# Loading x in rows behind the first modulation block, and turning and scaling it on TensorE with diagonal matrices

## The chip, the cores and the metric

The kernel runs on the 8 cores of one Trainium2 chip. The time is the device time of the slowest core, in microseconds (us). The cores don't talk to each other: each computes 128 rows of the output, and all hold the same program.

## The reference

One decoder layer on x (1024 tokens by 1024 columns, float32): a mixer (sparse attention beside a Mamba-2 scan) and an MLP. What matters for this change is how its first input is made and who reads it:

```
mod = c_act @ ada_w + ada_b                      # c_act = silu(c); six vectors of 1024
h = rms_norm(x, norm_g[0]) * (1 + sc_m) + sh_m   # rms_norm: x * rsqrt(mean(x*x, -1) + EPS) * g
proj = h @ w_in                                  # q, kv_lat, q_idx, k_idx, w_idx, z, xbc, dt, gates
```

All that follows (index scores, top-k, attention, convolution, scan, gates, MLP) reads slices of `proj`.

## The kernel before, in words

Each core needs h of all tokens up to its own 128 (the tokens of core c are padded in front with zeros to 1024), turned: 8 column tiles k of 128 features on the partitions by 1024 tokens. `x_t[:, k, :]` is x in that form, turned on the host. h is held as a sum of two parts that TensorE takes at its fast rate, `h_hi` (rounded, ScalarE) and `h_lo` (the rest, VectorE).

The stage at issue has no loop over layers and is written out by hand, engine by engine; each engine runs its own list in order and waits on semaphores.

- **SyncE** issues every DMA from one queue, in program order: the row c, the 8 tiles of x_t, small vectors, then `ada0[k]`, 8 blocks of 1 MB with the weights of the shift and the scale of column tile k, and, after the first of them, the narrow projection weights `small_raw` (1.4 MB).
- **Mean squares.** ScalarE squares each x_t tile (`x_sq`, L1022), TensorE sums over partitions with a column of ones, and a short chain over ScalarE, TensorE and VectorE makes the reciprocal root and spreads it as `rms` over all partitions (L1024 to L1034).
- **Modulation.** `ada_dot(k, part)` (L1289) is one VectorE pass over 128 by 1024 elements that multiplies a block with `c_row` (silu of c, spread) and sums: one column of `mod0`. Two of them and a small `make_gain` (L1295) give shift and gain of one column tile.
- **The column loop.** Per k VectorE scales x by gain and rms (L1316), ScalarE adds the shift and rounds (`h_hi`, L1063), VectorE makes `h_lo` (L1320), and GpSimd zeroes the last three tokens of every tile that lies before the sequence (`ends`, L648; its semaphore is `h_split`). The two dots of a later k stand between these steps.
- **Small projections.** TensorE (`small`, drawn in traces as L682, the one line of `mm`) takes each column tile as it comes: 8 token tiles by 3 products of 360 columns. When the last k is done, ScalarE and VectorE normalise the results, and with the first two token tiles read (`small_read`) the long convolution product `("U", 0)` starts. From there to the end TensorE is busy nearly all the time.
- GpSimd splits the first two convolution weights (`xw_low`, L612) and adds up `h_own` (L654) behind the ends.

PSUM has 8 banks; `two(b)` is a pair of them.

## Time and profile before

| | us |
|---|---|
| two timed runs | 691.24 and 763.52 (median 727.38) |
| the profiled execution, device time | 693.9 |
| its span, slowest core (core 5) | 691.9 |
| spans of all cores | 680.5 to 691.9 |
| TensorE busy on core 5 | 644.5 |
| VectorE busy | 516.0 |
| ScalarE busy | 374.9 |
| GpSimd busy | 154.6 |

The run of 763.52 was disturbed (the profiled one and that of 691.24 agree within 0.4%), and nothing below is measured against it. The profile is of core 5. Its times count from the start of the span; the device time is 2.0 us longer than the span. The granted clock reads 1.00 from the start, although the first TensorE passes over 512 columns start 0.85 us apart and later ones 0.43 us: before its first fall in a trace the reading says nothing.

### The profile page before, as it was taken

How to read it: one execution, taken by the hardware profiler on the slowest of the kernel's cores; microseconds unless marked ns; L12 is line 12 of the kernel's file. 1: busy time of each engine (PE TensorE's matmuls, PEld its weight loads, DVE VectorE, ACT ScalarE, POOL GpSimd, SP SyncE). 2: the span in 40 equal slices, each digit the busy share in tenths (PEclk: the TensorE clock that was granted, in tenths of full speed). 3: DMA queues.
4: the chain of work that ended last, by engine and by line, in shares of the span. 5: the costliest groups of instructions: out<-in, count | busy, mean ns of one | idle time of the engine just before them, and what ended most of it. 6: DMA issues, size and time to landing. Idle time of an engine off the chain costs nothing.

```text
span 691.9 us, 8228 instructions; the slowest of 8 cores (680.5 to 691.9 us)
## 1 busy us (share of the span) xinstructions
PE 644.5 (93%) x3082; PEld 517.8 (75%) x3082; DVE 516.0 (75%) x642; ACT 374.9 (54%) x448; POOL 154.6 (22%) x84
## 2 busy tenths in 40 slices
PE   8768799999989999999999988998999998899996
PEld 1367677888767888788777877786788885688885
DVE  0399657669688686787569788688886568799996
ACT  5423453554471454534251567586565565688884
POOL 0122521146662558427420100000010000000000
PEclk9769999999999999999899999999999999999999
DMA  8994312133553135314430389487364499499991
GB/s 241 332 322 135 91 31 91 31 92 91 165 173 119 62 121 183 126 58 148 130 148 1 103 250 330 142 300 244 121 212 159 147 305 373 155 306 341 326 341 74
DMA packets 32448, 123.17 MB, mean 178 GB/s; under 512 B 3605, under 2 KB 3861, under 8 KB 31002
## 3 DMA queue, kind: packets, MB, share of 16 engines
q1 hardware_dynamic: 32410, 122.67, 54.0%
q8 instruction: 24, 0.39, 0.2%
q14 instruction: 14, 0.11, 0.1%
HBM read 122.13 MB, written 0.52 MB: 177 GB/s over the span
## 4 chain that ended last, share of the span: by engine, by line
PE 66%; DVE 17%; DMA 5%; ACT 5%; issue 3%; POOL 2%; SPq 1%; DVEq 0%; ACTq 0%; POOLq 0%
PE ps L682 63%; DMA ada<-ada 3%; DVE ada L1289 3%; DVE conv L1383 1%; DVE part_lo L592 1%; DVE h_lo L1320 1%; DVE x_t L1316 1%; POOL ada_sum L623 1%; PE ps L844 1%; DMA ring<-w_units 1%; ACT part_hi L1058 1%; PE ps L927 1%; DVE low_extra L592 1%; DVE score L1359 1%; DVE conv L1385 1%
## 5 line engine op out<-in xcount | busy, mean ns | idle before, releaser
L1058 ACT CAST part_hi<-ring 128x1024 fp32r<-128x1024 f32 x136 | 140.8, 1050 | 34.8 <-PE ps L682 32.9
L682 PE MATMUL ps<-h_hi,xw_hi 128*128 128x512 f32 (+1 forms) x352 | 137.4, 390 | 3.2 <-DVE dt L1347 2.9
L682 PE MATMUL ps<-h_lo,xw_hi 128*128 128x512 f32 (+1 forms) x352 | 135.2, 384 | 0.0
L682 PE MATMUL ps<-h_hi,xw_lo 128*128 128x512 f32 (+1 forms) x352 | 108.9, 383 | 0.0
L1383 DVE SCALAR_TENSOR_TENSOR conv<-ps,vec_sb,conv 128x1023 f32<-128x1023 f32 (+2 forms) x48 | 54.0, 1126 | 52.5 <-ACT conv L1120 51.7
L592 DVE TENSOR_TENSOR part_lo<-ring,part_hi 128x1024 fp32r<-128x1024 f32 x68 | 81.6, 1221 | 14.9 <-ACT part_hi L1058 13.2
L592 DVE TENSOR_TENSOR low_extra<-ring,part_hi 128x1024 fp32r<-128x1024 f32 x68 | 80.9, 1220 | 7.2 <-ACT part_hi L1058 6.4
L612 POOL TENSOR_TENSOR xw_lo<-xw_raw,xw_hi 128x1024 fp32r<-128x1024 f32 x24 | 57.3, 2387 | 109.7 <-ACT xw_hi L1042 109.7
L682 PEld LDWEIGHTS ps<-h_hi,xw_hi 128*128 128x128 f32 x352 | 67.1, 191 | 15.6 <-issue 3.1
L682 PEld LDWEIGHTS ps<-h_hi,xw_lo 128*128 128x128 f32 x352 | 67.3, 191 | 13.2
L623 POOL TENSOR_TENSOR ada_sum<-ada_sum,ada_in_t 128x1024 f32<-128x1024 f32 x28 | 67.0, 2393 | 44.6 <-ACT ada_in_t L1048 42.5
L682 PEld LDWEIGHTS ps<-h_lo,xw_hi 128*128 128x128 f32 x352 | 67.2, 191 | 12.0
L1120 ACT ACTIVATE conv<-ps,vec_sb 128x1024 f32<-128x1024 f32 (+1 forms) x24 | 23.7, 988 | 78.7 <-PE ps L682 78.7
L1096 ACT ACTIVATE conv<-conv,vec_sb 128x1024 f32<-128x1024 f32 x16 | 18.4, 1152 | 43.5 <-DVE conv L1385 43.5
L1357 DVE MAX8 top<-score 128x8 f32<-128x1024 f32 x32 | 39.2, 1225 | 0.8
L1289 DVE CUSTOM_DVE_ANT_0 ada<-ada,c_row_sb,vec_sb 128x1024 f32<-128x1024 f32 x16 | 21.2, 1331 | 24.3 <-DMA ada<-ada 24.3
L1359 DVE MATCH_REPLACE8 score<-top,score 128x1024 f32<-128x1024 f32 x32 | 38.7, 1209 | 0.0
L682 PE MATMUL ps<-part_hi,own_hi 128*128 128x512 f32 x80 | 33.0, 413 | 2.3 <-DVE low_extra L592 2.3
L682 PE MATMUL ps<-small_hi,h_hi 128*128 128x360 f32 x64 | 22.9, 357 | 12.5 <-POOL h_lo L648 12.3
L1048 ACT ACTIVATE ada_in_t<-ada_in_t,c_act 128x1024 f32<-128x1024 f32 x28 | 30.9, 1138 | 4.5 <-DMA ada_in_t<-ada_rest 4.4
L682 PE MATMUL ps<-part_hi,own_lo 128*128 128x512 f32 x80 | 32.2, 403 | 0.0
L675 POOL TENSOR_TENSOR y_t_lo<-y_tm,y_t_hi 128x512 fp32r<-128x512 f32 x4 | 5.4, 1357 | 116.2 <-ACT y_t_hi L1187 116.2
(290 smaller groups left out, 1325.7 us busy)
## 6 DMA issues: line engine op xcount, KB each, us to landing
ring<-w_units SPq DMA_DIRECT2D x140, 512.0 KB, 7.3
ada_in_t<-ada_rest SPq DMA_DIRECT2D x32, 512.0 KB, 4.1
xw_raw<-w_conv SPq DMA_DIRECT2D x24, 512.0 KB, 4.9
ada<-ada SPq DMA_DIRECT2D x8, 1024.0 KB, 28.1
x_t<-xt SPq DMA_DIRECT2D x8, 512.0 KB, 9.6
small_raw<-w_small SPq DMA_DIRECT2D x1, 1440.0 KB, 19.5
w_uk_sb<-w_uk_t SPq DMA_DIRECT2D x1, 1024.0 KB, 8.9
w_uv_sb<-w_uv_r SPq DMA_DIRECT2D x1, 1024.0 KB, 7.5
```

Of the source, the lines that this page charges most:

```text
L592: engine.tensor_tensor(part_lo[s][:, :, :], ring_of(n)[:, :, :], part_hi[s][:, :, :].bitcast(F32), ALU.subtract).then_inc(unit_low[low_sid ...
L612: nc.gpsimd.tensor_tensor(xw_lo[s][:, :, :], xw_raw[s][:, :, :], xw_hi[s][:, :, :].bitcast(F32), ALU.subtract).then_inc(xw_split, 1)
L623: nc.gpsimd.tensor_tensor(ada_sum[b][:, :], ada_sum[b][:, :], ada_in_t[i % 2][:, :], ALU.add).then_inc(ada_added, 1)
L682: return nc.tensor.matmul(o, a, b, start=start, stop=stop)
L1048: nc.scalar.activation(t if k else ada_sum[b][:, :], t, ACT.Copy, scale=c_act[:, k:k + 1]).then_inc(ada_scaled, 1)
L1058: nc.scalar.copy(part_hi[n % PARTS][:, :, :], ring_of(n)[:, :, :]).then_inc(unit_rounded, 1)
L1096: nc.scalar.activation(dst, src, ACT.Silu, bias=bias).then_inc(silu_done, 1)
L1120: nc.scalar.activation(o, src, ACT.Copy, scale=vec[:, V_CW + TAPS * i + TAPS - 1:V_CW + TAPS * (i + 1)]).then_inc(tap_done, 1)
L1289: V.add(ve.tensor_tensor_reduce(out=ada0[k][:, part, :], in0=ada0[k][:, part, :], in1=c_row[:, :], scale=1.0, scalar=ada_bias[:, c], op0=A ...
L1357: ve.max(top8[:, :], score[:, :]).then_inc(topk_step, 1)
L1359: ve.match_replace(score[:, :], top8[:, :], score[:, :], TAKEN).then_inc(topk_step, 1)
L1383: V.link(ve.scalar_tensor_tensor(o, src, w, o, ALU.mult, ALU.add))
```

## The change

x is no longer turned on the host. It is loaded in rows (`x_tm`, token tiles t of 128 tokens by 1024 features), behind the identity matrix, the vectors and `ada0[0]`. For each token tile ScalarE squares and sums in one instruction and takes the root, VectorE takes the reciprocal and multiplies the identity by it, which gives a diagonal matrix `turn_diag[:, t]`, and TensorE multiplies each 128 by 128 block of the tile by that diagonal (`turn_scaled`), which turns and scales it at once, into PSUM. The blocks of columns k = 0 to 3 are made as the token tiles come, those of k = 4 to 7 after them, as PSUM banks come free (`XN_BANK`, copies `xn_copy` on ScalarE and two on VectorE). h in full precision (`h_full`) is then one ScalarE instruction with gain and shift as its operands, and `h_hi` a second one; `h_lo` is a plain subtraction on VectorE. The ends and the whole of `small_lo` move from GpSimd to VectorE, the two dots of the first column stand among the diagonals, the loads of `small_raw` and the splits of it are cut in pieces, and the first column takes its token tiles in the order `FIRST_TILES`, by bank.

```diff
+XN_BANK = (0, 1, 2, 3, 1, 2, 3, 0)
+FIRST_TILES = (6, 7, 2, 3, 4, 5, 0, 1)
...
+        def tiles_of(a):
+            return a.rearrange("p (t q) -> p t q", q=P)
+        def xn(k):
+            return h_full[:, k, :] if k < 4 else x_tm[:, :, (k - 4) * P:(k - 3) * P]
...
             sp.dma_start(c_in[:, :], d_c_row).then_inc(c_row_in, 16)
+            sp.dma_start(ident, d_consts[:, 0:P]).then_inc(consts_in, 16)
+            sp.dma_start(vec[:, :], d_vec).then_inc(vec_in, 16)
+            sp.dma_start(ada0[0].rearrange("p a b -> p (a b)"), d_ada0[0]).then_inc(ada0_in[0], 16)
+            for t in range(NT):
+                sp.dma_start(x_tm[:, t, :], d_x[t]).then_inc(x_in[t], 16)
             for k in range(KT):
-                sp.dma_start(x_t[:, k, :], d_xt[k]).then_inc(xt_in[k], 16)
-            sp.dma_start(vec[:, :], d_vec).then_inc(vec_in, 16)
-            sp.dma_start(consts[:, :], d_consts).then_inc(consts_in, 16)
-            for k in range(KT):
-                sp.dma_start(ada0[k].rearrange("p a b -> p (a b)"), d_ada0[k]).then_inc(ada0_in[k], 16)
+                if k:
+                    sp.dma_start(ada0[k].rearrange("p a b -> p (a b)"), d_ada0[k]).then_inc(ada0_in[k], 16)
                 if k == 0:
-                    sp.dma_start(small_raw[:, :, :], d_small).then_inc(small_in, 16)
-            sp.dma_start(rows[:, :], d_rows).then_inc(rows_in, 16)
+                    sp.dma_start(consts[:, P:4 * P], d_consts[:, P:4 * P]).then_inc(rest_in, 16)
+                    sp.dma_start(small_raw[:, 0:KT // 2, :], d_small[:, 0:KT // 2, :]).then_inc(small_in, 16)
+                if k == 2:
+                    sp.dma_start(small_raw[:, KT // 2:KT, :], d_small[:, KT // 2:KT, :]).then_inc(small_late_in, 16)
             sp.wait_ge(mod_ready, 1)
             load_xw(0)
             load_xw(1)
-            sp.wait_ge(small_split, 1)
-            sp.wait_ge(small_split_by_dve, 1)
+            sp.dma_start(rows[:, :], d_rows).then_inc(rows_in, 16)
+            sp.wait_ge(small_split_by_dve, 4)
             for n in range(FIRST_SPLIT):
...
-                pool.wait_ge(h_low_by_dve, k + 1)
-                for part in (h_hi, h_lo):
-                    ends = part[:, k, 0:OWN0].rearrange("p (t s) -> p t s", s=P)[:, :, P - TAPS + 1:P]
-                    nc.gpsimd.tensor_tensor(ends, ends.bitcast(F32), valid, ALU.mult).then_inc(h_low if part is h_hi else h_split, 1)
-                pool.wait_ge(h_low, k + 1)
             xw_low(0)
             xw_low(1)
-            pool.wait_ge(h_split, KT)
+            pool.wait_ge(h_split, 2 * KT)
...
+            def turn_scaled(k, t):
+                b = 2 * XN_BANK[k] + t // 4
+                return mm(ps[:, b, t % 4 * P:t % 4 * P + P], x_tm[:, t, k * P:(k + 1) * P], turn_diag[:, t, :], start=True, stop=True)
+            pe.wait_ge(c_row_ready, 1)
             for t in range(NT):
-                ins = mm(ps[:, 2, t:t + 1], rms[0:1, t * P:(t + 1) * P], one_row[:, 0:1], start=True, stop=True)
-            ins.then_inc(sums_turned, 1)
-            pe.wait_ge(consts_in, 16)
-            pe.wait_ge(rstd_ready, 1)
-            for t in range(NT):
-                ins = mm(ps[:, t // 4, (t % 4) * P:(t % 4 + 1) * P], stat[:, S_VR + t:S_VR + t + 1].broadcast_to([P, P]), ident,
-                         start=True, stop=True)
-            ins.then_inc(rms_done, 1)
+                pe.wait_ge(diag_made, t + 1)
+                for k in range(4):
+                    ins = turn_scaled(k, t)
+            ins.then_inc(xn_turned, 1)
+            for k in range(4, KT):
+                pe.wait_ge(*((xn_by_act, 1), (xn_by_act, 2), (xn_by_dve, 1), (h_made, 1))[k - 4])
+                for t in range(NT):
+                    ins = turn_scaled(k, t)
+                ins.then_inc(xn_turned, 1)
+            pe.wait_ge(rest_in, 16)
...
-            pe.wait_ge(rms_ready, 1)
             for k in range(KT):
-                pe.wait_ge(h_split, k + 1)
-                pe.wait_ge(small_split if k < KT // 2 else small_split_by_dve, 1)
-                for t in range(NT):
+                pe.wait_ge(h_split, 2 * k + 2)
+                pe.wait_ge(small_split_by_dve, k // 2 + 1)
+                for t in range(NT) if k else FIRST_TILES:
+                    if k == 0 and t in FIRST_TILES[::2]:
+                        pe.wait_ge(*((xn_by_dve, 2), (xn_by_act, 3), (xn_by_act, 4), (xn_by_act, 5))[FIRST_TILES.index(t) // 2])
                     small(k, t)
...
+            act.wait_ge(c_spread, 1)
+            nc.scalar.activation(c_row[:, :], two(4), ACT.Silu).then_inc(c_row_ready, 1)
+            act.wait_ge(one_ready, 2)
+            for t in range(NT):
+                act.wait_ge(x_in[t], 16)
+                v = stat[:, S_V + t:S_V + t + 1]
+                A.link(nc.scalar.activation(x_sq[:, :], x_tm[:, t, :], ACT.Square, accum_out=v))
+                nc.scalar.activation(v, v, ACT.Sqrt, scale=1.0 / D, bias=eps_col[:, :]).then_inc(root_ready, 1)
+            def xn_copy(k):
+                act.wait_ge(xn_turned, max(k - 2, 1))
+                nc.scalar.copy(xn(k), tiles_of(two(2 * XN_BANK[k])) if k >= 4 else two(2 * XN_BANK[k])).then_inc(xn_by_act, 1)
+            def h_slice(k):
+                act.wait_ge(mod_ready, k + 1)
+                if k:
+                    act.wait_ge(*{1: (xn_by_act, 1), 2: (xn_by_act, 2), 3: (xn_by_dve, 1), 4: (xn_by_dve, 2),
+                                  5: (xn_by_act, 3), 6: (xn_by_act, 4), 7: (xn_by_act, 5)}[k])
+                dst, src = h_full[:, k, :], xn(k) if k else two(2 * XN_BANK[0])
+                nc.scalar.activation(tiles_of(dst) if k >= 4 else dst, src, ACT.Identity, scale=gain[:, k:k + 1],
+                                     bias=mod0[:, 2 * k:2 * k + 1]).then_inc(h_made, 1)
+                act.wait_ge(h_made, k + 1)
+                nc.scalar.copy(h_hi[:, k, :], dst).then_inc(h_rounded, 1)
+            xn_copy(1)
+            xn_copy(2)
+            h_slice(0)
+            def small_high(j):
+                act.wait_ge(small_in if j < 2 else small_late_in, 16)
+                c = slice(2 * j, 2 * j + 2)
                 nc.scalar.copy(small_hi[:, c, :], small_raw[:, c, :]).then_inc(small_rounded, 1)
...
+            small_high(0)
+            for k in (5, 6, 7):
+                xn_copy(k)
+            for k in range(1, KT):
+                h_slice(k)
+                if k < 4:
+                    small_high(k)
+            xw_high(0)
+            xw_high(1)
...
+            ve.memset(eps_col[:, :], EPS).then_inc(one_ready, 1)
+            dve.wait_ge(consts_in, 16)
+            for t in range(NT):
+                if t == 2:
+                    dve.wait_ge(vec_in, 16)
+                    dve.wait_ge(c_row_ready, 1)
+                    ada_dot(0, 0)
+                elif t == 4:
+                    ada_dot(0, 1)
+                    make_gain(0)
+                dve.wait_ge(root_ready, t + 1)
+                r = stat[:, S_VR + t:S_VR + t + 1]
+                V.link(ve.reciprocal(r, stat[:, S_V + t:S_V + t + 1]))
+                ve.tensor_scalar(turn_diag[:, t, :], ident, r, None, ALU.mult).then_inc(diag_made, 1)
+            dve.wait_ge(xn_turned, 1)
+            ve.tensor_copy(xn(3), two(2 * XN_BANK[3])).then_inc(xn_by_dve, 1)
+            dve.wait_ge(xn_turned, 2)
+            ve.tensor_copy(xn(4), tiles_of(two(2 * XN_BANK[4]))).then_inc(xn_by_dve, 1)
+            def small_low(j):
+                dve.wait_ge(small_rounded, j + 1)
+                c = slice(2 * j, 2 * j + 2)
+                ve.tensor_tensor(small_lo[:, c, :], small_raw[:, c, :], small_hi[:, c, :].bitcast(F32), ALU.subtract).then_inc(small_split_by_dve, 1)
+            valid = vec[:, V_VALID:V_VALID + NT - 1].rearrange("p (t o) -> p t o", o=1).broadcast_to([P, NT - 1, TAPS - 1])
+            def h_low(k):
                 dve.wait_ge(h_rounded, k + 1)
-                ve.scalar_tensor_tensor(h_lo[:, k, :], x_t[:, k, :], mod0[:, 2 * k:2 * k + 1], h_hi[:, k, :].bitcast(F32),
-                                        ALU.add, ALU.subtract).then_inc(h_low_by_dve, 1)
-                if ahead:
-                    ada_dot(ahead, 1)
-                if k == 0:
-                    dve.wait_ge(small_rounded, 2)
-                    ve.tensor_tensor(small_lo[:, KT // 2:KT, :], small_raw[:, KT // 2:KT, :], small_hi[:, KT // 2:KT, :].bitcast(F32),
-                                     ALU.subtract).then_inc(small_split_by_dve, 1)
-                if k + 1 < KT:
-                    make_gain(k + 1)
+                V.link(ve.tensor_tensor(h_lo[:, k, :], h_full[:, k, :], h_hi[:, k, :].bitcast(F32), ALU.subtract))
+                for part in (h_hi, h_lo):
+                    ends = part[:, k, 0:OWN0].rearrange("p (t s) -> p t s", s=P)[:, :, P - TAPS + 1:P]
+                    ve.tensor_tensor(ends, ends.bitcast(F32), valid, ALU.mult).then_inc(h_split, 1)
+            h_low(0)
+            small_low(0)
+            for k in range(1, KT):
+                ada_dot(k, 0)
+                ada_dot(k, 1)
+                make_gain(k)
+                if k > 1:
+                    h_low(k - 1)
+                if k in (2, 4, 6):
+                    small_low(k // 2)
+            h_low(KT - 1)
```

The DMA queue of SyncE, at the program's start, before:

```order
L530 DMA c_in<-c_row 1x1024
L532 DMA x_t<-xt 128x1024 x8
L533 DMA vec_sb<-vec 128x200
L534 DMA consts_sb<-consts 128x512
L536 DMA ada_0_97<-ada 128x2048
L538 DMA small_raw<-w_small 128x2880
L536 DMA ada_1_98<-ada 128x2048
L536 DMA ada_2_99<-ada 128x2048
L536 DMA ada_3_100<-ada 128x2048
L536 DMA ada_4_101<-ada 128x2048
```

And after (`x_rows` is x in rows; the two `small_raw` lines are its halves):

```order
L541 DMA c_in<-c_row 1x1024
L542 DMA consts_sb<-consts 128x128
L543 DMA vec_sb<-vec 128x200
L544 DMA ada_0_98<-ada 128x2048
L546 DMA x_tm<-x_rows 128x1024 x8
L551 DMA consts_sb<-consts 128x384
L552 DMA small_raw<-w_small 128x1440
L549 DMA ada_1_99<-ada 128x2048
L549 DMA ada_2_100<-ada 128x2048
L554 DMA small_raw<-w_small 128x1440
L549 DMA ada_3_101<-ada 128x2048
```

x moved behind `ada0[0]` (here `ada_0`), and half of `small_raw` behind the third block.

VectorE, one column of the loop (the fourth), before; the ISA rows are a dot and its accumulator read:

```order
L1316 SCALAR_TENSOR_TENSOR x_t<-x_t,gain,rms 128x1024 [waits mod_ready]
L1289 ISA ada_4_101,mod_188<-ada_4_101,c_row_sb,vec_sb 128x1024 [waits ada0_in4]
L1289 ISA mod_188 128x1
L1320 SCALAR_TENSOR_TENSOR h_lo<-x_t,mod_188,h_hi 128x1024 [waits h_rounded]
L1289 ISA ada_4_101,mod_188<-ada_4_101,c_row_sb,vec_sb 128x1024
L1289 ISA mod_188 128x1
L1295 SCALAR_TENSOR_TENSOR gain<-mod_188,vec_sb 128x1 [waits dve_own]
```

And after:

```order
L1312 ISA ada_4_102,mod_189<-ada_4_102,c_row_sb,vec_sb 128x1024 [waits ada0_in4]
L1312 ISA mod_189 128x1
L1312 ISA ada_4_102,mod_189<-ada_4_102,c_row_sb,vec_sb 128x1024
L1312 ISA mod_189 128x1
L1318 SCALAR_TENSOR_TENSOR gain<-mod_189,vec_sb 128x1 [waits dve_own]
L1352 TENSOR_TENSOR h_lo<-h_full,h_hi 128x1024 [waits h_rounded,mod_ready]
L1355 TENSOR_TENSOR h_hi<-h_hi,vec_sb 128x7x3 [waits dve_own]
L1355 TENSOR_TENSOR h_lo<-h_lo,vec_sb 128x7x3
```

The pass over x_t is gone, the two dots stand together, and two small operations on 21 elements came behind the subtraction.

GpSimd at the end of the column loop, before:

```order
L648 TENSOR_TENSOR h_hi<-h_hi,vec_sb 128x7x3 [waits h_low_by_dve,h_low]
L648 TENSOR_TENSOR h_lo<-h_lo,vec_sb 128x7x3
L612 TENSOR_TENSOR xw_lo_93<-xw_raw_89,xw_hi_91 128x1024 [waits xw_rounded,h_low]
L612 TENSOR_TENSOR xw_lo_94<-xw_raw_90,xw_hi_92 128x1024 [waits xw_rounded]
L654 TENSOR_TENSOR h_own<-h_hi,h_lo 128x1024 [waits h_split]
```

And after, from its first instruction of the stage:

```order
L626 TENSOR_TENSOR xw_lo_94<-xw_raw_90,xw_hi_92 128x1024 [waits xw_rounded]
L626 TENSOR_TENSOR xw_lo_95<-xw_raw_91,xw_hi_93 128x1024 [waits xw_rounded]
L656 TENSOR_TENSOR h_own<-h_hi,h_lo 128x1024 [waits h_split]
L626 TENSOR_TENSOR xw_lo_94<-xw_raw_90,xw_hi_92 128x1024 [waits x_done,xw_rounded]
L663 COPY own_hi<-h_hi 128x1024
```

The ends are gone from this engine, and the first `xw_lo` waits for ScalarE alone.

## Rows read from the trace of the kernel before

**Rows 1.** The page: the chain that ended last, shares by engine

```profile
PE 66%; DVE 17%; DMA 5%; ACT 5%; issue 3%; POOL 2%; SPq 1%; DVEq 0%; ACTq 0%; POOLq 0%
```

**Rows 2.** The chain of waits, to 140 us: start, length, what

```profile
30.99 2.16 DVE ada L1289
...
75.53 0.23 POOL h_lo L648
75.81 0.78 PE ps L682 x3
...
78.52 1.97 DVE stat L1336
...
82.95 22.35 PE ps L682 x88
```

**Rows 3.** VectorE in order of time, one column: start, length, instruction

```profile
45.06 1.28 DVE L1316 SCALAR_TENSOR_TENSOR x_t<-x_t,gain,rms 128x1024 f32<-128x1024 f32 x1
46.26 1.28 DVE L1289 CUSTOM_DVE_ANT_0 ada<-ada,c_row_sb,vec_sb 128x1024 f32<-128x1024 f32 x1
...
47.57 1.28 DVE L1320 SCALAR_TENSOR_TENSOR h_lo<-x_t,mod,h_hi 128x1024 fp32r<-128x1024 f32 x1
...
50.29 1.28 DVE L1316 SCALAR_TENSOR_TENSOR x_t<-x_t,gain,rms 128x1024 f32<-128x1024 f32 x1
```

**Rows 4.** VectorE in order of time: the very first dot

```profile
23.21 1.28 DVE L1289 CUSTOM_DVE_ANT_0 ada<-ada,c_row_sb,vec_sb 128x1024 f32<-128x1024 f32 x1 [22.21 <-DMA ada<-ada]
```

**Rows 5.** ScalarE in order of time, 0 to 90 us

```profile
20.01 1.06 ACT L1022 ACTIVATE x_sq<-x_t 128x1024 f32<-128x1024 f32 x1 [0.66 <-PE ps L682]
...
31.50 1.01 ACT L1034 COPY rms<-ps 128x1024 f32<-128x1024 f32 x1 [2.74 <-PE ps L682]
...
57.97 1.04 ACT L1042 CAST xw_hi<-xw_raw 128x1024 fp32r<-128x1024 f32 x1
...
72.74 1.15 ACT L1063 ACTIVATE h_hi<-x_t,mod 128x1024 fp32r<-128x1024 f32 x1 [4.15 <-DVE x_t L1316]
...
76.98 0.19 ACT L1073 ACTIVATION_READ_ACCUMULATOR small_sq<-ps 128x1 f32 x1
...
80.52 0.21 ACT L1081 ACTIVATE stat<-stat 128x4 f32<-128x4 f32 x1 [2.14 <-DVE stat L1336]
```

**Rows 6.** VectorE: the page's groups, small_raw's tile, in order of time

```profile
L592 DVE TENSOR_TENSOR low_extra<-ring,part_hi 128x1024 fp32r<-128x1024 f32 x68 | 80.9, 1220 | 7.2 <-ACT part_hi L1058 6.4
...
L1326 DVE TENSOR_TENSOR small_lo<-small_raw,small_hi x1: 1652/1652/1652, 38.0 to 38.0; 128x1440 fp32r<-128x1440 f32 x1
...
114.01 0.19 DVE L1413 TENSOR_TENSOR dta<-dta,later 128x32 f32<-128x32 f32 x1
```

**Rows 7.** TensorE in order of time: float32 products of 128 columns

```profile
27.72 3.75 PE L682 MATMUL ps<-consts_sb,stat 128*128 128x128 f32 x16 [0.83 <-DVE stat L1307]
...
105.12 1.04 PE L825 MATMUL ps<-consts_sb,k_idx 128*128 128x128 f32 x8
```

**Rows 8.** Stretches of core 5: busy times, granted clock (PEclk), DMA

```profile
24.00:28.00 4.00, 2.73 (x17) 2.68 (x18) 1.30 (x5) 2.50 (x4) 0.00 (x0) 0.71 0.97 324
46.00:49.00 3.00, 3.00 (x20) 3.00 (x19) 2.98 (x5) 1.16 (x1) 0.00 (x1) 0.97 0.94 302
60.00:68.00 8.00, 5.98 (x35) 5.68 (x36) 7.84 (x12) 2.65 (x3) 2.18 (x4) 1.00 0.00 0
80.00:83.00 3.00, 0.12 (x2) 0.08 (x1) 2.57 (x11) 1.76 (x10) 2.76 (x2) 1.00 0.67 216
83.00:86.00 3.00, 3.00 (x9) 2.38 (x10) 2.50 (x12) 2.25 (x13) 0.00 (x0) 0.62 0.44 90
```

**Rows 9.** GpSimd, and VectorE beside it, in order of time

```profile
75.72 4.74 POOL L612 TENSOR_TENSOR xw_lo<-xw_raw,xw_hi 128x1024 fp32r<-128x1024 f32 x2
...
157.12 4.95 POOL L623 TENSOR_TENSOR ada_sum<-ada_sum,ada_in_t 128x1024 f32<-128x1024 f32 x2 [2.83 <-ACT ada_in_t L1048]
...
159.84 2.27 DVE L1455 CAST dta_own_hi<-dta 128x32 fp32r<-128x32 f32 x1
```

88 lines of the change are left out of this document (17 added, 71 removed).

## The prediction

> **What bounds the kernel now.** I read the chain of waits first. Over the whole span it runs through TensorE for 66% and through VectorE for 17% [rows 1], and in order of time it says where VectorE's share lies: from 31 to 76 us it goes through VectorE and almost nothing else, starting with a dot on `ada` at 30.99, and ends at 75.53 with GpSimd's last small pass on `h_lo` [rows 2]. Then come the last column of the small projections (75.81), a short chain with one odd wait (a `stat` operation of 1.97 us at 78.52), and at 82.95 the convolution products, behind which TensorE hardly stops. So the change is worth what it moves the 82.95, and two stamps decide that: when VectorE can start its column loop, and how long a column takes it.
>
> Two things set the start now. The first dot waits for its weights until 23.21 [rows 4], the second column's until 30.99 [rows 2]. One column takes 5.23 us on VectorE: from a pass over `x_t` at 45.06 to the next at 50.29, with the pass over x_t, two dots, `h_lo` and the gain [rows 3]. TensorE needs less for a column: it is busy 5.98 of 8 us in that stage [rows 8]. Seven more columns follow the first, and that makes the 75.53.
>
> **The start.** I work it out from x's last tile. In the queue of before, the block that landed at 23.21 has 5.6 MB in front of it and in it (x 4.19, vectors 0.10, constants 0.26, the block 1.05). After, the last x tile has 5.4 MB (identity and vectors 0.17, the block 1.05, x 4.19). At the same pace it lands at 23.21 x 5.4 / 5.6 = 22.4. Then: ScalarE squares it (1.06), reads the accumulator (0.19) and takes the root (0.21) [rows 5], less some overlap, 1.4; that is under the 1.65 us at which 0.52 MB tiles come, so no tile queues. VectorE's reciprocal and diagonal are two small operations, 0.19 each for the nearest [rows 6], with hand-overs 0.55: 24.35. TensorE's four blocks: 8 passes took 1.04 us late in the trace and 16 took 3.75 early [rows 7], two passes a block, so 0.26 or 0.47 a block. Which of the two it is depends on the clock. Late is the right one if the clock is up when the last tile comes. I take it: 25.4. Two copies from PSUM on ScalarE (1.01 each), the first column's h (1.15) and its rounding (1.04) [rows 5] bring 29.6. VectorE meanwhile makes its own two copies, the second of which waits for the blocks of k = 4 (26.4 to 28.4), and is free at 29.6 too. So the first `h_lo` starts at 29.6, before the second column's weights of now have even landed.
>
> **A column after.** The first dot of a column takes the time from 46.26 to 47.57, 1.3; the second dot and the gain take what is left of 47.57 to 50.29 once `h_lo` has gone (1.2), 1.5 [rows 3]; a hand-over with it, 2.9. A plain subtraction of 1024 elements costs 1.22 [rows 6], and the two ends 0.19 each by the nearest small operation: 1.6. Together 4.5, where it was 5.23; the pass over `x_t` (1.28) is gone and the ends (0.4) came. Of `small_lo` VectorE now does all: a pass of 1440 elements took 1.65 [rows 6], so one of 720 some 0.85, four of them, 3.3 in all where there was 1.6. The sum from the first `h_lo`: 7 x 2.9 + 8 x 1.6 + 3.3 = 36.4, which gives 66.0. The last `h_lo` waits for ScalarE's two passes (1.15 and 1.04) behind the last gain, of which one `h_lo` step of 1.6 covers most: 0.7. So the last ends are done at 66.7, if nothing is in their way. The weights don't hold it: the second block has 7.4 MB with it, which by the line through 5.6 MB at 23.21 and 8.1 MB at 30.99 lands at 28.7 and is wanted at 32; later ones come every 3.2 to 5.5 us, and a column takes 4.5 to 5.4. ScalarE needs 2.3 us a column, and TensorE works off a column's 24 products in 3.9 us as now (5.98 / 8 of 5.23). The ring loads wait for the last `small_lo` piece (about 59) and are used only after the first two convolution products, 35 us later; `rows` moved behind the convolution weights, which SyncE issues when the first gain is made.
>
> **What is in their way.** The `xw_low` passes of GpSimd stood behind the ends on its own engine; now the first starts as soon as ScalarE has rounded it, about 1.1 us after the last `h_hi`, which is while VectorE subtracts. Such a pass takes 4.74 / 2 = 2.37 [rows 9]. The odd wait of before is of this kind: the `stat` operation on 4 elements asked at 78.52 and was done at 80.49 [rows 2], when GpSimd's pair was done (75.72 + 4.74 = 80.46) [rows 9]; the dot of 30.99 took 2.16 instead of 1.28; a cast of 32 elements took 2.27 and ended at 162.11, 0.04 after a GpSimd pair (157.12 + 4.95) [rows 9]. So a VectorE operation that needs two operands from SBUF, or is of the kinds just named, waits for the GpSimd pass that is under way. The ends have both operands in SBUF. They will be wanted just after the subtraction, when GpSimd has taken over: +2.4, so the last `h_split` is at 69.1. The bounds are 0 (the ends get in first) and 4.8 (both GpSimd passes go first, and then the second wait, that of `stat`, is gone and gives about 2 back). I take 2.4, as in the rows.
>
> The Trainium skill says the same of this pair of ports, more sharply: by "SBUF — State Buffer", section "Who interferes with whom", whoever issues first has the shared pair for the whole instruction and the other is fully blocked. By it the sum has the 2.4; without it, it would be 66.7. The trace agrees with it in the three waits of [rows 2, 9].
>
> **From there on** the chain is that of now: from the last ends' completion at 75.76 to 82.95 are 7.2 us [rows 2], with a wait behind GpSimd in it, for which `h_own` stands ready after too. 69.1 + 7.2 = 76.3 against 82.95: 6.6 us. After that nothing in either list differs, and every load of the later stages is released by a step of the chain, not by a clock, so I let the 6.6 us reach the end whole. Against the profiled execution: 693.9 - 6.6 = 687.3; against 691.24, the other undisturbed run, 684.6. I forecast the middle, 686.0, a gain of 1%; the median of 727.38 has the disturbed run in it and is no base.
>
> **Rivals.**
>
> 1. **The clock is down while TensorE turns, for a time.** The turn is fed by DMA: four blocks (1 us) every 1.65 us. The granted clock fell between 24 and 28 us, after a pause and 16 tiny products, and fell to 0.62 after 3 us of near idleness (0.12 busy in 80 to 83) [rows 8]; it stayed at 1.00 in 60 to 68, where TensorE was busy three quarters. Pauses of 0.65 us lie nearer to the latter. If it falls all the same, a block costs 0.47 (the 0.50 of the record, 1.2 GHz, where 1.00 is 2.4 GHz): tile seven ends at 26.25, the first copy at 27.3, and it comes back as it did by 46 to 49 us, some 6 us after steady work began. 13 blocks slow, 19 fast: 37.9 instead of 33.8 for the last block. `xn_copy(7)` then ends at 39, ScalarE's second column at 41.2, wanted by VectorE at 37.9: 3.3 us of the 6.6 are lost, 689.3 on the same base. For it: that TensorE starts cold. Against it: eight tiles take 13 us, more than twice the time in which it came back.
>
> 2. **Slower than before: the clock stays down for the whole turn.** Then the last of 32 blocks ends at 27.3 + 15.0 = 42.3, the second column is ready at 45.6, 7.7 us after VectorE wants it, and the whole gain is gone: +1.1, 693.7. It decides from the point at which the last block ends 6.6 us after the time VectorE needs, that is 41. The Trainium skill has a rule that points there: "TensorE: Matmul & The Clock Gate", section "Part 4: PE-mode transpose", says that in transpose mode the full clock doesn't engage. By it, if it held of a product with a diagonal, every block would cost 0.47. The rows speak against that for plain products: the 128-column turns of 105.12 ran at 0.26 [rows 7].
>
> 3. **The ports do nothing.** The ends slip in ahead of GpSimd, the last `h_split` is at 66.7: gain 9, 683.6.
>
> 4. **x lands late.** The queue of before had x at its head; if the block and x come at a slower pace than the mean up to 23 us, everything shifts by it: 3 us late gives 689.3, and the diagonals still come out in order. That the change doesn't shorten VectorE's loop at all (dots starved of weights) is in this case too.
>
> **How the numbers follow.** The forecast has 0.54, the first rival 0.18, the second 0.06, the third 0.12, the fourth 0.10. The forecast's own range is +-2 (ends' price, landing time, two runs 0.4% apart): 684 to 688. With the third at its low end (683.6 less 1.4 for the spread of runs) and the first and fourth at their high end, the range is 682 to 691; the second rival and the tails lie outside. 2% of this kernel, about what a measurement of it can tell from no change, is 13.8 us: the gain would have to be twice the forecast, which no case above gives, and the loss is 1 us at worst. So within 2% has 0.93, faster 0.04, slower 0.03.
>
> **What would show it.** In the profile after: the last x tile squared near 22.4; blocks of 0.23 to 0.26 us with the clock at 1.00 from about 19 on; the first `h_lo` at 29.6; columns 4.5 us apart (5.3 with a `small_lo` piece); the last pair of ends 2.4 us late behind `xw_low`; the first convolution product at 76.3. It is wrong if the last copy `xn_copy(7)` ends after 36 (clock), if dots wait on DMA, if the ends cost far more than 0.2 each, or if the later stages swallow the lead.

## The result: 1.2% faster, by a lead won before the first convolution product

The changed kernel takes 683.7 us (median of 11 runs) against 692.4 us (median of 10 runs of the kernel before). The ratio, which leaves out disturbed runs as all ratios here do (without them the medians are 683.5 and 691.8), is 0.988, with a 95% interval from 0.985 to 0.991: a gain of 6 to 10.6 us. I had forecast 686.0, and 682 to 691. It is within the 2% that I took as the mark of no change, as forecast. The profiled execution took 685.8 us with a span of 684.0 on its slowest core, again core 5. The spans of the eight cores went from 680.5 to 691.9 (mean 685.5) to 672.8 to 684.0 (mean 678.0).

The page's shares hardly differ from before [rows 1]:

```profile
PE 66%; DVE 17%; ACT 6%; DMA 4%; issue 3%; POOL 2%; SPq 1%; DVEq 0%; ACTq 0%; POOLq 0%
```

The chain of waits of the changed kernel, core 5 (start, length, what), shows where the time came from:

```profile
7.76 16.66 DMA x_tm<-x_rows
24.44 1.16 ACT x_sq L1025 x2
26.49 1.17 PE ps L684 x8
28.75 2.07 PE ps L684 x16
30.84 1.23 DVE x_tm L1339
...
66.61 2.26 DVE h_hi L1355
69.02 0.78 PE ps L684 x3
...
71.73 1.89 DVE stat L1374
...
76.08 23.56 PE ps L684 x88
```

The first convolution product starts at 76.08, where it was 82.95 [rows 2]. The first 7.76 us of the chain are SyncE issuing loads; up to 24.44 it is x alone, then the turn. From 31 to 69 it is VectorE nearly all the time, as before, and the odd `stat` wait of 1.9 us is still there, behind GpSimd.

VectorE, one column (start, length, instruction) against [rows 3]:

```profile
44.68 1.23 DVE L1352 TENSOR_TENSOR h_lo<-h_full,h_hi 128x1024 fp32r<-128x1024 f32 x1
45.94 0.18 DVE L1355 TENSOR_TENSOR h_hi<-h_hi,vec_sb 128x21 fp32r<-128x21 f32 x1
46.04 0.17 DVE L1355 TENSOR_TENSOR h_lo<-h_lo,vec_sb 128x21 fp32r<-128x21 f32 x1
46.13 1.28 DVE L1312 CUSTOM_DVE_ANT_0 ada<-ada,c_row_sb,vec_sb 128x1024 f32<-128x1024 f32 x1
...
47.34 1.28 DVE L1312 CUSTOM_DVE_ANT_0 ada<-ada,c_row_sb,vec_sb 128x1024 f32<-128x1024 f32 x1
...
48.85 1.23 DVE L1352 TENSOR_TENSOR h_lo<-h_full,h_hi 128x1024 fp32r<-128x1024 f32 x1
```

A column takes 4.17 us (44.68 to 48.85) instead of 5.23; one with a `small_lo` piece 4.99. Read the starts, not the lengths: a dot lasts 1.28 by its own row, but the next one starts 1.21 after it, and the two end passes, 0.18 long, start 0.1 apart.

Core 5 alone is not the result, because the cores differ by up to 2.8 us in these stamps. So I took the same stamps from all eight (means, us; "length" is that of the 88 convolution passes, 20.7 where TensorE kept its clock and 22.0 to 23.6 where not):

| | last x tile squared | first `h_lo` | last ends done | small results squared | conv product starts | its length |
|---|---|---|---|---|---|---|
| before | 20.43 | 37.52 | 76.36 | 77.30 | 83.55 | 21.69 |
| after | 23.14 | 30.67 | 67.66 | 68.59 | 74.75 | 22.04 |

The lead at the product is 8.8 us. x comes 2.7 later; from the last tile to the first `h_lo` it takes 7.5 us where it was 17.1, which is 9.6 less; together the loop starts 6.85 earlier. The loop itself is 1.85 shorter (37.0 instead of 38.8). What follows takes a little of it back in these two profiles: the mean span is 7.5 us shorter, not 8.8. Of the difference, 0.35 is the longer product, and 0.9 lies behind it. There the same work took from 580.0 to 581.9 us in the means of these kernels and those below, so 0.9 is within their scatter. The medians of the runs behind the ratio are 8.3 us apart.

### The profile page after: what moved, and what is told of

It is laid out like the page before. It is cut to its first block, busy times and chain, and to the rows that moved or that the text cites. A ratio compares the mean times of both kernels' runs of the same rounds, so it can differ in the third digit from the quotient of the medians.

```text
span 684.0 us, 8397 instructions; the slowest of 8 cores (672.8 to 684.0 us)
## 1 busy us (share of the span) xinstructions
PE 635.2 (93%) x3146; PEld 521.5 (76%) x3146; DVE 515.9 (75%) x670; ACT 387.8 (57%) x475; POOL 141.6 (21%) x67
## 4 chain that ended last, share of the span: by engine, by line
PE 66%; DVE 17%; ACT 6%; DMA 4%; issue 3%; POOL 2%; SPq 1%; DVEq 0%; ACTq 0%; POOLq 0%
PE ps L684 63%; DVE ada L1312 2%; DMA x_tm<-x_rows 2%; DVE conv L1421 2%; POOL ada_sum L637 2%; DMA ada_in_t<-ada_rest 1%; PE ps L848 1%; DVE h_lo L1352 1%; ACT ada_in_t L1067 1%; DVE conv L1423 1%; DVE part_lo L606 1%; ACT conv L1143 1%; PE ps L931 1%; DVE decay L1502 1%; ACT part_hi L1077 1%
## 5 line engine op out<-in xcount | busy, mean ns | idle before, releaser
L684 PE MATMUL ps<-xw_tok,cross 128*128 128x512 f32 x56 | 26.6, 629 | 3.3 <-DVE decay L1502 3.3
L684 PE MATMUL ps<-turn_diag,x_tm 128*128 128x128 f32 x128 | 18.2, 307 | 11.9 <-DVE turn_diag L1335 10.8
```

The costliest lines, as they stand in the source:

```text
L684: return nc.tensor.matmul(o, a, b, start=start, stop=stop)
```

## The experiments

All ratios are against the kernel before, run beside each kernel on the same chip. The two kernels that leave out a product were run once each, without a ratio. The intervals of the single edits that came out faster touch or overlap that of the changed kernel, so what one of them is worth is read from the stamps (means over the eight cores) and not from its ratio.

### The turn made after x has landed

```diff
+            pe.wait_ge(diag_made, NT)
             for t in range(NT):
-                pe.wait_ge(diag_made, t + 1)
                 for k in range(4):
```

> Undoes one part: TensorE starts no block before the last diagonal is made, so all 64 blocks stand behind x's last tile and TensorE comes to them from 20 us of rest. If the clock comes down with the rest and back after some 6 us of work, as at 40 to 46 us of the kernel before, the 32 blocks of the first four columns end near 36.5 (13 at 0.47, 19 at 0.23) instead of 26.9 (mean of the cores), the first `h_lo` at 40 instead of 30.7, and the kernel takes 692 to 693, the time of the kernel before: the lead then hangs on turning while x lands. If only the work counts and the clock stays up, they end at 33.5, the first `h_lo` at 37.5, 689 to 690.

Measured: 0.9992 (0.9981 to 1.0003). The whole gain is gone, and the stamps are those of before to 0.4 us or better from the ends on (ends 76.18, product 83.27). TensorE in order of time, on the slowest core:

```profile
25.79 10.31 PE L684 MATMUL ps<-turn_diag,x_tm 128*128 128x128 f32 x64 [19.62 <-DVE turn_diag L1335]
```

Started after 19.6 us of rest, the 32 blocks (64 passes) take 10.3 us. In the changed kernel on core 5 the turn starts at 15.29. Its first 16 blocks take 6.41 us; those of the last two tiles, and the 32 behind them, go at 0.22 to 0.23 each:

```profile
15.29 6.41 PE L684 MATMUL ps<-turn_diag,x_tm 128*128 128x128 f32 x32 [9.19 <-DVE turn_diag L1335]
...
24.29 1.16 PE L684 MATMUL ps<-turn_diag,x_tm 128*128 128x128 f32 x8 [0.21 <-DVE turn_diag L1335]
26.49 1.16 PE L684 MATMUL ps<-turn_diag,x_tm 128*128 128x128 f32 x8 [1.04 <-DVE turn_diag L1335]
28.75 7.41 PE L684 MATMUL ps<-turn_diag,x_tm 128*128 128x128 f32 x64 [1.10 <-ACT h_full L1031]
```

(x8 is four blocks; the passes start 0.11 us apart, and the end of the last is in the 1.16.) The columns k = 0 to 3 behind the last tile cost 1.16 us instead of 10.3, and the loop started 8.5 us later without that (39.20 against 30.67). With a late turn, what the loop saves (1.85) goes into a first `h_lo` that is 1.7 later than before. So the whole gain hangs on turning while x lands.

### x ahead of the first modulation block

```diff
-            sp.dma_start(ada0[0].rearrange("p a b -> p (a b)"), d_ada0[0]).then_inc(ada0_in[0], 16)
             for t in range(NT):
                 sp.dma_start(x_tm[:, t, :], d_x[t]).then_inc(x_in[t], 16)
+            sp.dma_start(ada0[0].rearrange("p a b -> p (a b)"), d_ada0[0]).then_inc(ada0_in[0], 16)
...
-                if t == 2:
-                    dve.wait_ge(vec_in, 16)
-                    dve.wait_ge(c_row_ready, 1)
-                    ada_dot(0, 0)
-                elif t == 4:
-                    ada_dot(0, 1)
-                    make_gain(0)
...
+            ada_dot(0, 0)
+            ada_dot(0, 1)
+            make_gain(0)
             dve.wait_ge(xn_turned, 1)
```

> Undoes one part: x is loaded ahead of the first modulation block, and its two dots stand behind the last diagonal; TensorE turns as in the changed kernel. The last x tile has 1.05 MB less in front and should be squared 3 us earlier (mean of cores 20.1 instead of 23.1); the block lands at 24 to 25, its gain is made at 27, ScalarE wants it at 26. If the start of the column loop is set by x's last tile, the first `h_lo` comes 2 to 2.5 us earlier (28.4 instead of 30.7) and the kernel takes 681.5. If the order block first is what gives the lead (the other theory: the first modulation column made while x lands), the loop starts later than 30.7 and the kernel takes 685 or more.

Measured: 0.983 (0.981 to 0.985), some 3.5 us under the changed kernel by the two ratios, whose intervals touch at 0.985. The last tile is squared at 20.05 (3.1 earlier), the first `h_lo` at 28.37 (2.3 earlier), the product at 72.76 (2.0 earlier). The block in front of x is a cost of the change and no part of its gain. Not all of the 3.1 comes through, because now the first dot waits for the block, 1.0 to 1.8 us on each of the eight cores; on core 2:

```profile
25.44 1.28 DVE L1312 CUSTOM_DVE_ANT_0 ada<-ada,c_row_sb,vec_sb 128x1024 f32<-128x1024 f32 x1 [1.67 <-DMA ada<-ada]
```

### The kernel before with its block first

```diff
+            sp.dma_start(vec[:, :], d_vec).then_inc(vec_in, 16)
+            sp.dma_start(consts[:, :], d_consts).then_inc(consts_in, 16)
+            sp.dma_start(ada0[0].rearrange("p a b -> p (a b)"), d_ada0[0]).then_inc(ada0_in[0], 16)
             for k in range(KT):
                 sp.dma_start(x_t[:, k, :], d_xt[k]).then_inc(xt_in[k], 16)
-            sp.dma_start(vec[:, :], d_vec).then_inc(vec_in, 16)
-            sp.dma_start(consts[:, :], d_consts).then_inc(consts_in, 16)
             for k in range(KT):
-                sp.dma_start(ada0[k]...
+                if k:
+                    sp.dma_start(ada0[k]...
```

> The kernel before with one part of the change: the vectors, the constants and the first modulation block are loaded ahead of x; x is still turned on the host and `rms` still made over partitions. x's last tile lands 4 us later and the chain to `rms` with it, from 32.5 to 36.5, while the dots of two columns are done by then: the first `h_lo` comes 1.5 to 2.5 us later than in the kernel before (39 to 40 instead of 37.5) and the kernel takes 694 to 695 against 692.5. If the order alone gave the lead, the first `h_lo` would come earlier and the time fall below 691.

Measured: 1.0079 (1.0061 to 1.0098), 5.5 us slower. The sign was right and the size missed by a factor of two or more: last tile squared 5.9 us later (26.33), first `h_lo` 5.2 later (42.70). TensorE's sums of the squares on core 5, in the kernel before and then in this one:

```profile
6.54 16.81 PE L682 MATMUL ps<-x_sq,unit_tile 128*1 128x512 f32 x32
```

```profile
12.84 16.86 PE L684 MATMUL ps<-x_sq,unit_tile 128*1 128x512 f32 x32 [6.62 <-ACT x_sq L1024]
```

They take 16.8 us in both, in one run without a rest of note (the first seven or eight passes 0.85 us apart, the rest 0.43), and ScalarE waits for TensorE between its squares (0.66 in [rows 5]). The last tile of x landed at 18.3 in the kernel before and was squared at 20.01; here it landed at 22.6 and was squared at 26.36. So in the kernel before, the start isn't paced by x's landing but by these sums; what delays the first tile (11.73 against 5.43 on this core) delays the last as much, 6.3 us. I had read that start as bound by its loads. It is also why the changed kernel, with the same block in front, loses less: it has no such sums, and goes from the first square to the last in 12.6 us (11.80 to 24.44) where before took 14.6 (5.43 to 20.01). On the slowest core, VectorE also finds GpSimd in its way:

```profile
34.77 3.17 DVE L1297 SCALAR_TENSOR_TENSOR gain<-mod,vec_sb 128x1 f32<-128x1 f32 x1
```

The first `gain` is 0.2 us of work that here took 3.17 beside GpSimd's 3.22 on `small_lo`.

### GpSimd's long passes behind the ends

```diff
-            xw_low(0)
-            xw_low(1)
             pool.wait_ge(h_split, 2 * KT)
+            xw_low(0)
+            xw_low(1)
```

> GpSimd waits for the last ends before its two xw_low passes; all else as in the changed kernel. If the 2.26 us of the last `h_hi` end pass is a wait for the GpSimd pass under way, that pass takes 0.2 again, the last ends are done about 2.1 us earlier (mean of the cores 65.6 instead of 67.7), and, since `stat` then waits behind the same pair as it did in the kernel before, the first convolution product starts 2.1 us earlier too: about 681.5 against 683.7. If the pass is slow for another reason (TensorE reading h_hi, the semaphore), it stays at 2.3 us and the pair only comes later: no gain, or up to 2 us slower.

Measured: 0.984 (0.9823 to 0.9857), and the product 2.2 us earlier (72.58), as expected. VectorE and GpSimd of the changed kernel, at the end of the loop:

```profile
65.35 1.23 DVE L1352 TENSOR_TENSOR h_lo<-h_full,h_hi 128x1024 fp32r<-128x1024 f32 x1 [0.82 <-ACT h_hi L1043]
66.61 2.26 DVE L1355 TENSOR_TENSOR h_hi<-h_hi,vec_sb 128x21 fp32r<-128x21 f32 x1
68.80 0.17 DVE L1355 TENSOR_TENSOR h_lo<-h_lo,vec_sb 128x21 fp32r<-128x21 f32 x1
71.73 1.88 DVE L1374 TENSOR_SCALAR stat<-stat 128x4 f32<-128x4 f32 x1 [2.76 <-ACTq L1101]
```

```profile
66.36 4.86 POOL L626 TENSOR_TENSOR xw_lo<-xw_raw,xw_hi 128x1024 fp32r<-128x1024 f32 x2 [65.92 <-ACT xw_hi L1061]
71.19 2.39 POOL L656 TENSOR_TENSOR h_own<-h_hi,h_lo 128x1024 f32<-128x1024 f32 x1
```

and VectorE in the experiment (core 6):

```profile
65.48 0.18 DVE L1354 TENSOR_TENSOR h_hi<-h_hi,vec_sb 128x21 fp32r<-128x21 f32 x1
65.58 0.18 DVE L1354 TENSOR_TENSOR h_lo<-h_lo,vec_sb 128x21 fp32r<-128x21 f32 x1
70.14 0.48 DVE L1373 TENSOR_SCALAR stat<-stat 128x4 f32<-128x4 f32 x1 [4.39 <-ACTq L1100]
```

The wait is what I had forecast: the end pass took 2.26 beside GpSimd and 0.18 without it, and the ends are done 2.4 earlier. In this run the loop also started 0.3 earlier (first `h_lo` at 30.35 against 30.67), which is no work of the edit; from there to the ends it is 2.1 less. But I had charged the wait to the path whole, and only a fifth of it was on it: the small results are squared 0.76 earlier (67.83 against 68.59), 0.44 of it by the edit. The other 1.4 of the 2.2 come from the second wait, `stat`, 0.46 instead of 1.86. What is late instead of the ends is TensorE with the column before the last, which it leaves only at 68.85 on core 5 of the changed kernel, 0.12 before the ends are done. Two bounds end there together.

### The ends back on GpSimd

```diff
-                V.link(ve.tensor_tensor(h_lo[:, k, :], ...
-                for part in (h_hi, h_lo):
-                    ends = ...
-                    ve.tensor_tensor(ends, ...).then_inc(h_split, 1)
+                ve.tensor_tensor(h_lo[:, k, :], ...).then_inc(h_low_by_dve, 1)
...
+            for k in range(KT):
+                pool.wait_ge(h_low_by_dve, k + 1)
+                for part in (h_hi, h_lo):
+                    ends = ...
+                    nc.gpsimd.tensor_tensor(ends, ...).then_inc(h_split, 1)
             xw_low(0)
             xw_low(1)
```

> Undoes one part: the ends go back to GpSimd, in front of its xw_low passes. VectorE loses 0.3 us a column (8 x 0.3 = 2.4) and the last ends have no xw_low pass in front (2.1): if moving the ends to VectorE cost that, the last ends are done at 63.2 to 64.5 instead of 67.7 (a dot may wait some 0.2 us for each GpSimd pass) and the kernel takes 679.5 to 680.5. If the move was what shortened the loop (the rival: GpSimd's passes waited over 1 us each behind the dots, 1.13 us instead of 0.22, and TensorE waited for them), the last ends come no earlier and the kernel takes 684 or more.

Measured: 0.9862 (0.984 to 0.9884), between the two times I had expected and not told from the changed kernel. The last ends are done 3.3 us earlier (64.39), and the small results are squared at 68.53, where they were: nothing of the 3.3 arrives there. The product comes 0.8 earlier, by a shorter `stat` wait. The row of stretches, 60 to 68 us (busy time of TensorE, its weight loads, VectorE, ScalarE, GpSimd; then clock and DMA), of the changed kernel and then of this one:

```profile
60.00:68.00 8.00, 7.27 (x44) 6.97 (x43) 7.04 (x11) 4.55 (x5) 1.64 (x1) 1.00 0.63 188
```

```profile
60.00:68.00 8.00, 8.00 (x51) 8.00 (x50) 4.31 (x7) 4.19 (x4) 3.38 (x6) 1.00 0.74 231
```

TensorE is busy 8.00 of 8 us, here and on the other seven cores: it is the bound of the loop's end. GpSimd pays for VectorE's dots in the loop, 1.2 us for passes that take 0.22 when nobody is in the way:

```profile
45.84 1.20 POOL L659 TENSOR_TENSOR h_hi<-h_hi,vec_sb 128x21 fp32r<-128x21 f32 x1 [2.67 <-DVE h_lo L1358]
47.00 1.24 POOL L659 TENSOR_TENSOR h_lo<-h_lo,vec_sb 128x21 fp32r<-128x21 f32 x1
...
65.78 0.22 POOL L659 TENSOR_TENSOR h_lo<-h_lo,vec_sb 128x21 fp32r<-128x21 f32 x1
```

### One of three products left out, with the ends on GpSimd and on VectorE

Both kernels leave out a part of the result, so their times say something of that stage alone.

```diff
                 o = ...
-                mm(o, h_hi[:, k, r], small_lo[:, k, :])
                 ins = mm(o, h_lo[:, k, r], small_hi[:, k, :], stop=(k == KT - 1))
```

> This is the kernel of e4 (end passes on GpSimd) with one of the three products of the small matmul left out, h_hi with the low half of the small weight, in each of the eight columns; the output is less exact by that term. If TensorE is what ends the loop in e4 (mean over the cores: last ends at 64.4 us, yet TensorE done and the small result squared only at 68.5), a third of its loop work gone brings the square some 3 us earlier, to 65 to 66 us. If instead VectorE or GpSimd ended it, the square stays within 0.5 us of 68.5.

> This is the changed kernel with the same product of the small matmul left out, h_hi with the low half of the small weight; the output is less exact by that term. In the changed kernel the last column is made free at 67.7 us and the square comes at 68.6 us (means over the cores). If VectorE with its wait on GpSimd's port ends the loop, as I predicted, the square stays at 68.2 to 68.6 us. If TensorE is as late by itself, so that the port wait costs next to nothing, it is the wait that still holds the square there, and both this kernel and the one without the wait would have to lose more: this kernel alone would move by under 0.5 us, e9 by some 3 us.

Measured in the first: squared at 65.38, 3.15 earlier than in the kernel with all three (68.53). Measured in the second: 68.60 on seven cores, where the changed kernel has 68.59 over all, with the end pass still in its wait:

```profile
66.11 2.24 DVE L1354 TENSOR_TENSOR h_hi<-h_hi,vec_sb 128x21 fp32r<-128x21 f32 x1
```

On the eighth, core 0, both end passes waited, each for one of GpSimd's two passes, and the square came at 70.71; the `stat` wait was gone there:

```profile
64.93 4.78 POOL L626 TENSOR_TENSOR xw_lo<-xw_raw,xw_hi 128x1024 fp32r<-128x1024 f32 x2 [64.49 <-ACT xw_hi L1060]
65.20 2.26 DVE L1354 TENSOR_TENSOR h_hi<-h_hi,vec_sb 128x21 fp32r<-128x21 f32 x1
67.38 2.37 DVE L1354 TENSOR_TENSOR h_lo<-h_lo,vec_sb 128x21 fp32r<-128x21 f32 x1
```

So either bound holds the loop's end at 68.5 by itself. Take away TensorE's and VectorE with the port wait holds it (second kernel); take away VectorE's and TensorE holds it (the ends on GpSimd); take away both and it moves 3.2 us (first kernel).

### The square root with its own bias

```diff
-                    act.wait_ge(small_var, t // 2 + 1)
-                    nc.scalar.activation(stat[:, c], stat[:, c], ACT.Sqrt).then_inc(small_root, 1)
+                    nc.scalar.activation(stat[:, c], stat[:, c], ACT.Sqrt, bias=eps_col[:, :]).then_inc(small_root, 1)
...
-                    dve.wait_ge(small_sq_done, t // 2 + 1)
-                    ve.tensor_scalar(stat[:, c], stat[:, c], EPS, None, ALU.add).then_inc(small_var, 1)
```

> The `stat` operation of VectorE (adding EPS to the four mean squares) is left out for a bias in ScalarE's root, which gives the same values; the rest is as in the changed kernel. It took 1.88 us on the chain in the profile after, where its later copies take 0.16. If the chain from the last ends to the first convolution product really goes through this wait, the product starts 1.88 + 0.25 (a hand-over less) = 2.1 us earlier: about 681.6. If something beside it stands ready no earlier (the GpSimd split, a bank), nothing moves: 683.7.

Measured: 0.9834 (0.981 to 0.9857). The `stat` operation that waited for GpSimd is gone. x landed 0.2 and the first `h_lo` came 0.5 later in this run (on two cores TensorE's clock fell during the turn, as shown further down); from the ends' completion to the product it is 5.24 us instead of 7.09, and the product starts at 73.46. The reciprocal and the PSUM reads that follow on VectorE didn't wait for GpSimd, though its pass was still under way.

### All that helped, together

Two kernels take x first and the bias in the root; the one has GpSimd's passes behind the ends beside them, the other the ends on GpSimd.

> The changed kernel with the three edits together: x loaded ahead of the first block with its dots behind the diagonals, GpSimd waiting for the ends, EPS as a bias in ScalarE's root. The start gives 2.0, and of the other two the `stat` wait can be won only once: from the first square of the small projections to the convolution product the way is 4.3 us without it, TensorE's last column starts where its work lets it (2.3 earlier with the start). The product starts at 70.3 to 71 (mean of the cores, 74.75 in the changed kernel) and the kernel takes 679.5 to 680.5. If the edits add up in full (2.2 + 2.0 + 1.9), it starts at 68.6 and takes 677.5 to 678.

> As the one before, but with the ends on GpSimd and its xw_low passes behind them by order. VectorE's loop is 2.4 us shorter, but GpSimd's passes wait behind the dots (1.2 us each) and TensorE, which needs 4.0 us a column, is the bound: it gets its columns 1.5 to 2.5 us later each. If TensorE bounds the end of the loop, the product starts no earlier than in the kernel with ends on VectorE, 70.3 to 71.5, 680 or a little above. If VectorE still bounds it, it starts 2 us earlier, and the kernel takes 678.

Measured: 0.9787 (0.9766 to 0.9809) and 0.9795 (0.9779 to 0.9812), products at 69.87 and 71.39. The first has the lowest ratio here, 2.1% under the kernel before, but isn't told from the second. It took some 2 us less than I had expected. The chain of its profiled core (core 0) from the last dots on:

```profile
61.65 4.77 PE ps L683 x27
...
68.63 0.19 DVE stat L1369
...
70.83 20.71 PE ps L683 x88
```

TensorE now ends the loop, no `stat` wait is left, and the product has its full clock.

## Why the prediction was right, and where not

**The start** was right in its mechanism and 2 us off on core 5. The last tile was squared at 24.44 where I had 22.4:

```profile
24.44 1.06 ACT L1025 ACTIVATE x_sq<-x_tm 128x1024 f32<-128x1024 f32 x1 [0.73 <-DMA x_tm<-x_rows]
```

"At the same pace" was the step that failed. In the first 4 us core 5 moved 46 GB/s where the kernel before moved 101:

```profile
0.00:4.00 4.00, 1.65 (x2) 0.83 (x3) 0.17 (x2) 1.28 (x1) 0.20 (x4) 1.00 0.54 46
```

With the next two stretches that is 2.25 MB by 12 us instead of 2.52 MB, some 0.8 us at 339 GB/s, the pace of the kernel after 16 us; the DMA engines were as busy, so the narrow loads that now come first (512 and 800 bytes a row) are the likely reason, which no run tests alone. The stretches from 12 to 24 us moved 0.1 MB less than before, 0.3 us more. The rest is that I scaled by the bytes in front of the tile alone. By the sum of the stretches the core had moved 6.2 MB when the last tile landed at 24.4, with 5.4 MB in its queue up to that tile; in the kernel before it was 6.1 MB when the block landed at 23.0, with 5.6. The loads behind had taken 0.3 MB more, some 0.9 us. This was a half of my fourth rival; its other half, dots starved of weights, didn't happen.

**From the last tile on** I had 7.2 us to the first `h_lo` (22.4 to 29.6) and it took 7.54 (24.44 to 31.98). The blocks behind the last tile went at 0.23. It was not so all along the turn. On core 5 the passes start 0.21 apart up to 20.6 and 0.11 apart from then on, so the first 12 blocks took 0.43 each; on the eight cores the pace changed between 18.5 and 22.0. The granted clock reads 1.00 there, but as said of the kernel before, that reading says nothing so early. So my first rival, a clock down for a time, did come up; it cost nothing, because TensorE had caught up before the last tile (it rests 0.32 us at 21.7). So it was in the profiled run of the changed kernel. In the kernel with the bias in the root, whose turn is the same, the clock fell on cores 2 and 4, at 27.8 and 29.3, for 3.4 us; core 2:

```profile
28.00:32.00 4.00, 4.00 (x23) 4.00 (x24) 0.51 (x1) 3.51 (x4) 0.00 (x0) 0.60 0.97 338
```

There the first `h_lo` came 9.1 and 8.8 us after the last tile was squared, where it is 7.5 on all cores of the changed kernel: the rival's mechanism, at 1.3 to 1.6 us and not the 3.3 that I wrote to it. It happened on one core more with the ends on GpSimd (9.0) and on none of the other 45 of the six kernels with this order of loads and this turn. With x first, the clock fell during the turn on four cores of 24. The second rival, a clock down throughout, came up nowhere. My sign for a low clock, `xn_copy(7)` ending after 36, would have misled: it ended at 37.21, 2.4 later than my sum gives, because everything behind the last tile was late by that much. By the Trainium skill, "TensorE: Matmul & The Clock Gate", section "Part 4: PE-mode transpose", transpose mode doesn't engage the full clock; the trace shows that this turn, a plain product with a diagonal, isn't under that rule: 0.23 a block.

**The column loop** I had at 39.5 from the first `h_lo` to the last ends with the port wait in it (29.6 to 69.1); it took 37.0 (31.98 to 68.97). The step that failed is the size of a column. I had sized two of its terms too large: dots at 1.3 that start 1.21 apart, and ends at 0.19 each that cost 0.1; a column was 4.17, not 4.5, and seven of them give 2.3. I had taken the lengths of rows where I had to take the distances of their starts; [rows 3] showed 1.2 between a pass over x_t and the dot behind it.

**What was in the way.** The port wait came as forecast, and at its size, 2.26 for 2.4 more. The Trainium skill's rule ("SBUF — State Buffer", section "Who interferes with whom") that whoever issues first has the shared pair for the whole instruction agrees with the trace: 2.26 with GpSimd's pass under way, 0.18 with none. What I had wrong was its price. I had set TensorE aside at 3.9 us a column because that is less than VectorE's 4.5; but the last two columns come only 2.4 us apart, and there its 4.0 a column end at the same time as the ends. So some 1.6 of the 2.1 that the ends gain without the wait were covered. The third rival, in which the ends slip in, would not have given the 9 us that I wrote to it: without the wait on the ends, the square comes 0.4 earlier, not 2.4. (Ports that did nothing at all would have taken the `stat` wait with them, 1.9 us from the square to the product in the kernel with the bias in the root.) My upper bound, both GpSimd passes first and no `stat` wait, came up on one core of the 40 in the five kernels that have the ends on VectorE with GpSimd beside them.

**From there on** it was 7.11 us on core 5 from the ends to the product (68.97 to 76.08), where I had 7.2. So 76.08 against my 76.3 is luck: 2.4 late at the first `h_lo` and 2.5 early in the loop cancel.

**The size of the gain.** I had 6.6 us and it was 8.3 between the medians of the runs behind the ratio. The step that failed is the base: I worked out all stamps on core 5 and took its lead for that of the kernel. Core 5's product came 6.87 us earlier; the mean over the cores came 8.8 earlier, as core 5 was the second earliest of the eight before (82.95, the mean 83.55) and the last after (76.08, the mean 74.75). That x lands late on core 5 (24.44 against 23.14) is most of it. Had I been right on core 5 in each step, I would still have been 1.4 us short. How a lead at the product becomes one at the end stays open to about 1 us: the mean span gained 7.5, core 5's 7.9.

## What to carry to other kernels

Work that needs only a tile of an input is worth moving under that input's landing, and the check on it is what remains behind the last tile: here 7.5 us in place of 17.1 was most of the gain. Before you price a wait at an end of a loop, work out when the next engine in the chain would be free without it: where the last steps come closer together than the steady ones, an engine that has slack all along may have none. And take a stage's cost from the distance of starts, and from all cores, not from the lengths of rows on one.

## What the runs showed of the hardware that I had not expected

**TensorE's clock at the long product.** The 88 passes take 20.7 us on some cores and 22.0 to 23.6 on others. Two stretches of the changed kernel on core 5, right behind the product's start at 76.08, have the granted clock (the number before the DMA share) at 0.50 and 0.74:

```profile
76.00:80.00 4.00, 3.92 (x9) 3.14 (x10) 3.38 (x17) 3.13 (x17) 0.00 (x0) 0.50 0.02 4
80.00:84.00 4.00, 4.00 (x14) 3.15 (x13) 3.32 (x16) 0.68 (x4) 0.00 (x0) 0.74 0.00 0
```

0.50 is the lower of the two levels, 1.2 GHz. Over the twelve kernels and eight cores each, by TensorE's rest between its last small pass and the product:

| kernels | rest, us | cores with the longer product |
|---|---|---|
| no `stat` wait, or a short one (passes behind the ends, bias in the root, the two combined) | 0.9 to 1.4 | 0 of 32 |
| ends on GpSimd | 1.4 to 2.3 | 2 of 8 |
| before, after, x first, late turn | 2.8 to 2.9 | 20 of 32 |
| before with its block first | 2.9 | 7 of 8 |
| two products (both), without the one core below | 3.6 to 4.1 | 14 of 15 |

The one core left out of the last row had a rest of 0.9 and kept its clock. With the same rest of 2.8 to 2.9 some cores lose the clock and some not; what decides between them, no run here shows. So a wait of 1.9 us ahead of a long product cost up to 2.9 us more behind it, and the edits that took that wait away gained more than their stamps: bias in the root moved the product by 1.3 us and the length by 1.3 more.

**Cold and warm blocks.** 32 float32 blocks of 128 by 128 took 10.3 us after a rest of 19.6 us; 32 more of the same kind took 7.41 in the changed kernel. That is the price of the turn's start in a rest, and the landing of x hides it. In both kernels the passes went from 0.21 to 0.11 us apart while the turn was under way.

**Which operations wait for GpSimd.** With a GpSimd pass under way, the 21-element end pass took 2.26 us, the 4-element addition 1.9 and the one-element `gain` 3.17; reciprocals and operations that read PSUM took their usual 0.18 and 0.48. It goes the other way too: GpSimd's end passes took 1.2 beside the dots and 0.22 without them.
